# Both rings of split weights begin 64 bytes further up, at 64 modulo 128

## The chip, the cores and the metric

One core of one Trainium2 chip runs the whole program in one launch. The metric is the time of an execution on the device in microseconds, median of several runs. Engines are named as in the profile: PE is TensorE (PEld its loads of stationary tiles), ACT ScalarE, DVE VectorE, POOL GpSimd, SP the engine that issues most of the DMAs.

## What is computed

Three transformer layers on 512 tokens of width 1024, in fp32. The first layer has 16 extra tokens (528 in all) and is made of two gated feed-forward networks of width 2816, the first on 528 tokens, the second on 512, around a mixer:

```python
f = swiglu(rmsnorm(h, g1), w_gate, w_up, w_down)     # silu(h @ w_gate) * (h @ w_up) @ w_down
h = h + 0.5 * rmsnorm(f, g2)
m = hybrid_mixer(rmsnorm(h, g3), w_in, ...)          # stick-breaking and latent attention, gated
h = h + rmsnorm(m, g4)
f = swiglu(rmsnorm(h, g5), w_gate2, w_up2, w_down2)
h = h + 0.5 * rmsnorm(f, g6)
```

The other two layers have a mixer each (a recurrence with an mLSTM; attention in a window of 128), a feed-forward network of width 3072 with a convolution of 3 taps, and a gate with a projection of a second input `p`. In nearly all of it the work is products of an activation of 512 or 528 tokens with a weight matrix of 1024 or some 3000 rows.

## The kernel before

**Products.** Activations lie transposed: 128 features on the partitions, tokens along the free axis, so that a weight tile of 128 x 128 is the stationary operand and a row of 512, 264 or 256 tokens the moving one. To keep fp32's precision each operand is split into a high part rounded to the type `float32r` and a low part, the remainder, and each product is three matmuls (`mm3`, L304 to L308): high x high, high x low, low x high. The loads of the stationary tiles run beside the matmuls.

**Rings.** Weights stream through three rings of 4 slots of 1024 columns (4096 bytes per partition): SP's DMAs fill `wraw`, ScalarE copies a slot to `whi` (`split_hi`, L292), GpSimd subtracts to get `wlo` (`split_lo`, L300 and L301), TensorE reads both. Each slot is handed on by semaphores: `raw_landed`, `hi_done`, `lo_done`, `chunk_used`. All stages of the program take their weights from these rings, in one order of chunks (`STREAM`). A 128 x 128 tile is 512 bytes of a slot, so stationary tiles in the rings are at multiples of 512 bytes from the ring's start.

**Places.** All tiles are put by hand into one arena, by their offset from `base0`, which is rounded to a multiple of 64. `o_raw`, `o_hi`, `o_lo` are the rings, `o_h` the residual stream `h`, `o_x` the normalized activation (`xh`, `xl`), `o_big` and `o_tmp` all else; the later offsets are sums on the earlier. All offsets of rings and areas are multiples of 128 before. Where an address is given modulo 128 below, it is counted from `base0`. What a moving tile's address is beside the ring's depends on the stage:

- Stages on 512 tokens (second feed-forward network, both later layers) have rows of 2048 bytes (`xh512`, `hid2h`, `mixh`, `ayh`, `x6h`): all moving tiles are at 0 modulo 128. An exception is `yh`, `yl` (L216) in the product `hyout`, at 16.
- Stages of the first network and of the mixer's input `win` have rows of 528 tokens, 2112 bytes, or of 264 tokens, 1056 bytes (`hid1h`, `f1gutops`): moving tiles are at 0, 32, 64 and 96 in turn.
- Where values are projected (L2171 to L2173, latent attention; L2573 to L2575, mLSTM), the ring is the moving operand and the activation the stationary one.
- `hyif` has tiles of 36 columns, 144 bytes.

**The gate/up stages** (`s_gate_up`, L756 and after; `f1gu` on 528 tokens with `H == 2`, `f2gu` on 512 with `H == 1`). After some plain turns a pair of row blocks is computed with 7 products instead of 8 (`product`, `two` in the TensorE part): operands are sums of weight quarters and of activation quarters, 4 column tiles each, 3 matmuls per tile. There are 18 such units in `f1gu` (264 columns) and 16 in `f2gu` (256 columns). The sums' high and low parts, `oph` and `opl`, are written over the rings `whi` and `wlo` themselves: tile `jj` of 512 columns is half a slot. In `f2gu` they begin 64 bytes further up than the ring. The last tile's end then lies beyond the half slot in which it begins, so that the first writes of ScalarE (`hi_first`, `hi45`) wait for one chunk more to be used than in `f1gu` (`free_after`, L981). ScalarE's order there is `hi12`, `hi_first`, the `silu` of the last plain turn, `hi45`, `hi6`, `high`, `seed_y`; `seed_y` (L1016) copies one bank of sums to another, on which TensorE's third product of the unit goes on.

Of the kernel before, what the change touches and what calls it, by code (L numbers as in the profile page):

```python
# [16 lines left out]
F32R = mybir.dt.float32r  # L17
# [4 lines left out]
P = 128  # L22
# [71 lines left out]
def program(nc, d, out):  # L94
    with ExitStack() as ctx:
# [22 lines left out]
        def at(name, off, shape, dt=F32):  # L118

            n = 4 * int(np.prod(shape[1:]))  # L120
            assert off + n <= 56800 * 4, (name, off, n)
            return nc.alloc_sbuf_tensor_at(name, shape, dt, offset=base0 + off, align_bytes=4)


        o_raw, o_hi, o_lo = 0, 16384, 32768
        o_h = 49152
        o_x = o_h + 4 * DT * TK
        o_big = o_x + 8 * DT * TK
        o_tmp = o_big + 98304
# [626 lines left out]
        def s_gate_up(name, xn, gain, n, summed, o_floor, o_fifth, plain):  # L756
            base = BASE[name]
            H = 2 if n == TK else 1
# [21 lines left out]
            hr = at(name + "hr", o_lo_hid, [P, 2 * FF1T, w2])  # L780
            tops = at(name + "tops", o_big + 24 * n, [P, 4, 2, 4, w2], F32R)
            topr = at(name + "topr", o_big + 24 * n, [P, 4, 2, 4, w2])
            o_op = 0 if H == 2 else 64
            oph = at(name + "oph", o_hi + o_op, [P, 7, 512], F32R)
            opl = at(name + "opl", o_lo + o_op, [P, 7, 512], F32R)

            def pair(ap):

# [2 lines left out]
            def val(p, a, k):  # L791

                j, c = p
                return a * c + k if j is None else 2 * a * j + (a * c + k)
# [4 lines left out]
            def opening(p, c):  # L799

                return p[0] is None and p[1] == c

            def landed(eng, p, second):
                j, c = p
                r = base // RING + plain + c // 2 + 1
                eng.wait_ge(*raw_landed[2 * (c % 2) + second](16 * r if j is None else 16 * j + 16 * r))

            def raw(p, second):
                s = 2 * (p[1] % 2) + second
                return wraw[:, s, :].rearrange("p (a q) -> p a q", a=2)  # L810
# [149 lines left out]
            def act(act):  # L960
# [20 lines left out]
                def free_after(p, k, chunk):  # L981
                    if opening(p, 0):
                        act.wait_ge(*chunk_used(base + 4 * plain - 4 + chunk))
                    else:
                        act.wait_ge(*prod(val(p, 7, k - 7)))
# [5 lines left out]

                def hi_first(p):
                    landed(act, p, 0)
                    free_after(p, 4, 2 if H == 2 else 3)
                    act.activation(oph[:, 0:4:3, :], raw(p, 0), ACT.Copy).then_inc(hi_done.s, 1)

                def hi45(p):
                    act.wait_ge(*sums(val(p, 4, 4)))
                    free_after(p, 6, 3 if H == 2 else 4)
                    act.activation(oph[:, 4:6, :], ssum[:, 2:4, :], ACT.Copy).then_inc(op_high.s, 1)  # L1000

                def hi6(p):
# [35 lines left out]
                def two(p, before, after):  # L1038
                    if before:
                        silu(before)  # L1040
                    hi6(p)
                    if opening(p, 0):
                        high(act, plain - 1)
                    seed_y(p)
                    keep_fifth(p)
                    seed_z(p)
                    hi12(after)
                    hi_first(after)
                    hi45(after)
                for j in range(plain - 1):  # L1050
                    if 4 * j + 8 < 4 * plain:
                        split_hi(act, base, 4 * j + 8)
                        split_hi(act, base, 4 * j + 9)
                    high(act, j)
                    if 4 * j + 8 < 4 * plain:
                        split_hi(act, base, 4 * j + 10)
                        split_hi(act, base, 4 * j + 11)
                    if H == 1 and j == plain - 2:
                        hi12((None, 0))
                        hi_first((None, 0))  # L1060
                    opened(act, j + 1)
                if H == 2:
                    hi12((None, 0))
                    hi_first((None, 0))
                hi45((None, 0))
                two((None, 0), None, (None, 1))
                two((None, 1), (None, 0), (None, 2))
# [2621 lines left out]
        set_eps()  # L3689
        summed = s_load()  # L3690
        led = s_gate_up("f1gu", "n1", "ffn1_pre", TK, summed, B + 92928, B + 95040, PLAIN["f1gu"])
        ple = PlePart(0, (o_x + 8448, o_x + 12544, o_tmp + 4224, B + 92928), (4, 5, 6, 7))
        parts = s_out("f1dn", (6, 6, 5, 5), rhs_hid(TK), TK, 2, led[:3], f, ple, ready=led[3])
# [4 lines left out]
        parts = s_out("wout", (8,), lambda kt, i: (mixh[:, kt, :], mixl[:, kt, :]), T, 4, None, f_mix, ple, led)  # L3698
        summed = s_post_raw("mix_post", T, 1.0, f_mix, parts, "n3", "ffn2_pre", ple, {2: 7, 3: 8})
        led = s_gate_up("f2gu", "n3", "ffn2_pre", T, summed, B + 45056, B + 94208, PLAIN["f2gu"])  # L3700
        ple = PlePart(2, (o_x + 9216, o_x + 13312, B + 45056, B + 94208), (3, 5, 1, 6))
        parts = s_out("f2dn", (6, 6, 5, 5), rhs_hid(T), T, 2, led[:3], f512, ple, ready=led[3])
# [200 lines left out]
```

## Time and profile before

| | |
|---|---|
| median of 3 runs | 2483.31 us (2483.14 to 2483.47) |
| the profiled execution | 2483.6 us |
| its span, first to last instruction | 2481.8 us |
| TensorE busy | 2461.1 us, 13516 matmuls |
| VectorE, ScalarE, GpSimd busy | 1415.2, 1045.7, 986.5 us |
| HBM traffic | 91 GB/s over the span |

How to read it: the duration of a matmul in the profile is that of one alone, from its start to its modelled end; those of a stream overlap, so that the distance between starts is what a matmul costs. In a table of windows the count holds each instruction that touches the window. The words "stationary" and "moving" follow the names in a row: `PS<-xh,whi` writes the sums `PS` from the moving tile `xh` and the stationary tile `whi`.

### The profile page before, as it was taken

What the parts mean: (1) busy time and instruction counts of PE and PEld (TensorE: products, weight loads), DVE (VectorE), ACT (ScalarE), POOL (GpSimd) and SP (SyncE); (2) the same over time, 40 slices, a digit from 0 to 9 for tenths busy, and PEclk for the clock granted to TensorE, in tenths of its full rate; (3) what the DMA queues carried; (4) which work ended last, traced back from release to release, by engine and by line L of the source; (5) the groups of instructions that cost most, each with busy time, mean ns of one, the idle gap of its engine ahead of it and who ended that gap; (6) DMA issues with size and microseconds to landing.
All of it is one profiled execution on the core that took longest, in us unless ns stands there. A gap on an engine that the chain in (4) does not pass through costs nothing.

```text
span 2481.8 us, 37092 instructions
## 1 busy us (share of the span) xinstructions
PE 2461.1 (99%) x13516; PEld 2070.7 (83%) x13516; DVE 1415.2 (57%) x1904; ACT 1045.7 (42%) x1566; POOL 986.5 (40%) x729
## 2 busy tenths in 40 slices
PE   9999999999999999999999999999999999999999
PEld 9999999957777789988776788888887678888887
DVE  7988114376446679931696656653355845665213
ACT  5556224375334455542574322232244842322222
POOL 3001553303224430055352655554453055555443
PEclk9999999999999999999999999999999999999999
DMA  4333333202112233333321323222232223222322
GB/s 163 109 103 94 109 102 102 80 1 60 60 60 90 97 102 110 106 116 103 102 94 43 102 93 101 93 97 98 93 128 82 64 85 102 94 100 94 110 93 85
DMA packets 72764, 230.97 MB, mean 93 GB/s; under 512 B 9361, under 2 KB 9745, under 8 KB 72658
## 3 DMA queue, kind: packets, MB, share of 16 engines
q1 hardware_dynamic: 64704, 216.27, 26.8%
q10 hardware_dynamic: 7954, 13.26, 1.7%
q8 instruction: 69, 1.13, 0.2%
q14 instruction: 37, 0.30, 0.0%
HBM read 220.58 MB, written 5.24 MB: 91 GB/s over the span
## 4 chain that ended last, share of the span: by engine, by line
PE 94%; DVE 4%; ACT 1%; issue 1%; DMA 0%; POOL 0%; SPq 0%; DVEq 0%; ACTq 0%
PE PS L306 24%; PE PS L308 24%; PE PS L307 23%; PE PS L895 5%; PE PS L897 4%; PE PS L896 4%; PE PS L2297 1%; DVE ast__155 L3569 0%; PE PS L1939 0%; PE PS L2323 0%; PE PS L1920 0%; PE PS L2958 0%; PE PS L2309 0%; PE PS L2969 0%; PE PS L3542 0%
## 5 line engine op out<-in xcount | busy, mean ns | idle before, releaser
L300 POOL TENSOR_TENSOR wlo<-wraw,whi 128x512 fp32r<-128x512 f32 (+2 forms) x351 | 462.3, 1317 | 1425.0 <-ACT whi L292 1424.9
L306 PE MATMUL PS<-xh,whi 128*128 128x512 f32 (+1 forms) x1672 | 621.1, 371 | 1.6 <-POOL wlo L301 0.8
L308 PE MATMUL PS<-xh,wlo 128*128 128x512 f32 (+1 forms) x1672 | 614.1, 367 | 0.0
L307 PE MATMUL PS<-xl,whi 128*128 128x512 f32 (+1 forms) x1672 | 613.8, 367 | 0.0
L292 ACT ACTIVATE whi<-wraw 128x1024 fp32r<-128x1024 f32 (+2 forms) x351 | 351.2, 1002 | 592.5 <-PE PS L308 578.9
L301 POOL TENSOR_TENSOR wlo<-wraw,whi 128x512 fp32r<-128x512 f32 (+2 forms) x351 | 524.7, 1495 | 0.0
L306 PEld LDWEIGHTS PS<-xh,whi 128*128 128x128 f32 x1672 | 313.4, 187 | 58.0 <-issue 2.2
L308 PEld LDWEIGHTS PS<-xh,wlo 128*128 128x128 f32 x1672 | 313.4, 187 | 52.6
L307 PEld LDWEIGHTS PS<-xl,whi 128*128 128x128 f32 x1672 | 313.5, 187 | 52.3 <-issue 1.4
L306 PE MATMUL PS<-hid2h,whi 128*128 128x512 f32 x560 | 218.4, 390 | 0.0
L307 PE MATMUL PS<-hid2l,whi 128*128 128x512 f32 x560 | 217.9, 389 | 0.0
L308 PE MATMUL PS<-hid2h,wlo 128*128 128x512 f32 x560 | 217.9, 389 | 0.0
L1544 DVE TENSOR_TENSOR h<-PS,h 128x512 f32<-128x512 f32 x24 | 16.6, 691 | 205.2 <-PE PS L308 205.2
L1360 DVE TENSOR_TENSOR gp<-PS,rb_up 128x1024 f32<-128x1024 f32 x24 | 29.4, 1224 | 174.1 <-PE PS L308 174.1
L1647 DVE TENSOR_SCALAR f<-PS 128x528 f32<-128x528 f32 (+1 forms) x16 | 11.2, 700 | 204.6 <-ACT sq L1631 193.4
L306 PEld LDWEIGHTS PS<-hid2h,whi 128*128 128x128 f32 x560 | 105.1, 188 | 22.6 <-DVE h L1544 0.8
L307 PEld LDWEIGHTS PS<-hid2l,whi 128*128 128x128 f32 x560 | 105.1, 188 | 22.0 <-issue 0.2
L308 PEld LDWEIGHTS PS<-hid2h,wlo 128*128 128x128 f32 x560 | 105.1, 188 | 21.9
L550 ACT ACTIVATE xh<-h,vec 128x512 fp32r<-128x512 f32 (+1 forms) x64 | 46.3, 727 | 154.5 <-DVE h L1544 107.0
L1370 DVE SCALAR_TENSOR_TENSOR gc<-gp,vec,gc 128x512 f32<-128x512 f32 x96 | 110.9, 1213 | 0.0
L306 PE MATMUL PS<-hid1h,whi 128*128 128x264 f32 x352 | 100.3, 285 | 0.0
L307 PE MATMUL PS<-hid1l,whi 128*128 128x264 f32 x352 | 100.3, 285 | 0.0
(558 smaller groups left out, 5033.9 us busy)
## 6 DMA issues: line engine op xcount, KB each, us to landing
wraw<-w_up_dram SPq DMA_DIRECT2D x96, 512.0 KB, 3.2
wraw<-w_dn_dram SPq DMA_DIRECT2D x48, 512.0 KB, 3.2
wraw<-w_f2gu_dram SPq DMA_DIRECT2D x44, 512.0 KB, 3.3
wraw<-w_f1gu_dram SPq DMA_DIRECT2D x41, 512.0 KB, 3.2
wraw<-w_hyin_dram SPq DMA_DIRECT2D x24, 512.0 KB, 3.2
wraw<-w_win_dram SPq DMA_DIRECT2D x18, 512.0 KB, 3.2
wraw<-w_gate_dram SPq DMA_DIRECT2D x16, 512.0 KB, 3.2
wraw<-w_pg_dram SPq DMA_DIRECT2D x16, 512.0 KB, 3.2
```

The lines of the kernel that those rows point to most:

```text
L292: act.activation(whi[:, s, 0:size], wraw[:, s, 0:size], ACT.Copy).then_inc(hi_done.s, 1)
L300: pool.tensor_tensor(wlo[:, s, 0:half], wraw[:, s, 0:half], whi[:, s, 0:half].bitcast(F32), ALU.subtract)
L301: pool.tensor_tensor(wlo[:, s, half:size], wraw[:, s, half:size], whi[:, s, half:size].bitcast(F32), ALU.subtract).then_inc(lo_done.s, 1)
L306: pe.matmul(out_, whi[:, s, a:b], xhi, start=start, stop=False, skip_group_check=True)
L307: pe.matmul(out_, whi[:, s, a:b], xlo, start=False, stop=False, skip_group_check=True)
L308: return pe.matmul(out_, wlo[:, s, a:b], xhi, start=False, stop=stop, skip_group_check=True)
L550: act.activation(dh[:, t, 0:n], h[:, t, 0:n], ACT.Copy, scale=v_(gain, t)).then_inc(high.s, 1)
L895: pe.matmul(o, oph[:, jj, a], high[:, kt, :], start=start and kt == 0, stop=False, skip_group_check=True)
L896: pe.matmul(o, oph[:, jj, a], low[:, kt, :], start=False, stop=False, skip_group_check=True)
L897: ins = pe.matmul(o, opl[:, jj, a], high[:, kt, :], start=False, stop=kt == 3, skip_group_check=True)
L1360: dve.tensor_tensor(gp[:, :, 2:T + 2], bank(0, 2), spread(rb_up, 1), ALU.mult).then_inc(g_read.s, 1)
L1370: ins = dve.scalar_tensor_tensor(gc[:, m, :], gp[:, m, tap:T + tap], vec[:, bass.ds(2 * j + (cw + FF2T * tap + m), 1)], gc[:, m, :], ALU.m ...
```

## The change

The two rings `whi` and `wlo` begin 64 bytes further up, at 64 modulo 128 (16448 and 32832). `wraw` stays. `h` and all that follows begin 128 bytes further up, so that all other tiles keep their place modulo 128. `oph` and `opl` begin where the rings begin in both gate/up stages: in `f1gu` they move with the rings, in `f2gu` they were at 64 already and have whole slots again, and ScalarE's two waits in `f2gu` are those of `f1gu`.

```diff
-        o_raw, o_hi, o_lo = 0, 16384, 32768
-        o_h = 49152
+        o_raw, o_hi, o_lo = 0, 16448, 32832
+        o_h = 49280
...
-            o_op = 0 if H == 2 else 64
-            oph = at(name + "oph", o_hi + o_op, [P, 7, 512], F32R)
-            opl = at(name + "opl", o_lo + o_op, [P, 7, 512], F32R)
+            oph = at(name + "oph", o_hi, [P, 8, 512], F32R)
+            opl = at(name + "opl", o_lo, [P, 8, 512], F32R)
...
                 def hi_first(p):
                     landed(act, p, 0)
-                    free_after(p, 4, 2 if H == 2 else 3)
+                    free_after(p, 4, 2)
...
                 def hi45(p):
                     act.wait_ge(*sums(val(p, 4, 4)))
-                    free_after(p, 6, 3 if H == 2 else 4)
+                    free_after(p, 6, 3)
```

## Rows read from the trace of the kernel before

**Rows 1.** The page, parts 1 and 2: busy time of the engines, granted clock in 40 slices.

```profile
PE 2461.1 (99%) x13516; PEld 2070.7 (83%) x13516; DVE 1415.2 (57%) x1904; ACT 1045.7 (42%) x1566; POOL 986.5 (40%) x729
...
PEclk9999999999999999999999999999999999999999
```

**Rows 2.** The page, part 4: the chain that ended last, by engine.

```profile
PE 94%; DVE 4%; ACT 1%; issue 1%; DMA 0%; POOL 0%; SPq 0%; DVEq 0%; ACTq 0%
```

**Rows 3.** Waits of TensorE over the span: us in total, times, longest.

```profile
PE PS L3526 <- DVE asx L3588: 2.8, 4, 1.0
...
PE PS L306 <- POOL wlo L301: 0.8, 1, 0.8
```

**Rows 4.** Groups of TensorE by form: count, then busy us and mean ns of one.

```profile
L306 PE MATMUL PS<-xh,whi 128*128 128x512 f32 x1312 | 516.8, 394 | 1.2 <-POOL wlo L301 0.8 <-DVE zh L2859 0.3
...
L306 PE MATMUL PS<-hid2h,whi 128*128 128x512 f32 x560 | 218.4, 390 | 0.0
...
L306 PE MATMUL PS<-xh,whi 128*128 128x264 f32 x352 | 101.1, 287 | 0.4 <-POOL wlo L434 0.3
```

**Rows 5.** Windows, TensorE alone: stretch, its length, busy us and count of matmuls.

```profile
core 0: us, PE busy (x), PEclk, DMA share, GB/s
60.00:240.00 180.00, 180.00 (x1486) 1.00 0.31 99
256.00:370.00 114.00, 114.00 (x934) 1.00 0.37 110
384.00:400.00 16.00, 16.00 (x71) 1.00 0.09 34
...
920.00:1060.00 140.00, 140.00 (x1236) 1.00 0.32 106
...
1383.00:1413.00 30.00, 30.00 (x130) 1.00 0.27 88
1440.00:1670.00 230.00, 230.00 (x1017) 1.00 0.29 98
...
2310.00:2420.00 110.00, 110.00 (x487) 1.00 0.29 97
```

**Rows 6.** Timeline of TensorE, hyif between hyin (start us, duration us, instruction).

```profile
1197.41 0.40 PE L306 MATMUL PS<-xh,whi 128*36 128x512 f32 x1
...
1198.12 0.40 PE L306 MATMUL PS<-xh,whi 128*128 128x512 f32 x1
...
1205.66 0.39 PE L306 MATMUL PS<-xh,whi 128*36 128x512 f32 x1
...
1206.34 0.39 PE L306 MATMUL PS<-xh,whi 128*128 128x512 f32 x1
```

**Rows 7.** Timeline of TensorE, the values of the latent attention, first and last.

```profile
597.21 0.39 PE L2172 MATMUL PS<-whi,cl 128*128 128x512 f32 x1
...
600.47 0.40 PE L2171 MATMUL PS<-whi,ch 128*16 128x512 f32 x1
```

**Rows 8.** Timeline of TensorE, projection of p behind a stall at 840 us.

```profile
840.51 0.40 PE L627 MATMUL PS<-ple_pl,ple_wh 128*128 128x512 f32 x1
...
842.37 0.39 PE L625 MATMUL PS<-ple_ph,ple_wh 128*128 128x512 f32 x1
...
845.09 0.39 PE L625 MATMUL PS<-ple_ph,ple_wh 128*128 128x512 f32 x1
```

**Rows 9.** Timelines of TensorE and of ScalarE, first operand products of f2gu.

```profile
913.21 0.28 PE L895 MATMUL PS<-xh,f2guoph 128*128 128x256 f32 x1
...
915.91 0.28 PE L897 MATMUL PS<-f2gutops,f2guopl 128*128 128x256 f32 x1
916.40 0.36 PE L895 MATMUL PS<-f2gutops,f2guoph 128*128 128x256 f32 x1 [0.21 <-ACT PS L1016]
...
913.46 1.06 ACT L1000 ACTIVATE f2guoph<-f2gussum 128x1024 fp32r<-128x1024 f32 x1 [3.43 <-PE PS L308]
...
915.90 0.36 ACT L1016 ACTIVATE PS<-PS 128x256 f32<-128x256 f32 x1
```

## The prediction

> **What bounds the kernel now.** I read the page first. TensorE is busy for 2461.1 of 2481.8 us, at the full granted clock in every slice [rows 1]; the chain that ended last is 94% TensorE [rows 2]. The waits of TensorE come next: the longest, on the attention's `asx`, sums to 2.8 us, and the only wait on the ring's `wlo` behind the first stage is 0.8 us [rows 3]. So no split, no DMA and no VectorE step sets the time. It is the number of products times the distance from one start to the next. The means in the groups (394 ns for 512 columns [rows 4]) are latencies of pipelined products and are of no use for this; the distance has to be made from starts. In the table of windows, where products alone run, I divide window plus one duration by the count [rows 5]:
> - tiles of 512 columns, moving rows 2048 bytes long and at 0 modulo 128 relative to the ring: (230 + 0.39) / 1017 = 226.5 ns, and (110 + 0.39) / 487 = 226.7 ns. From the starts it is 226.7.
> - 256 columns, `oph`/`opl` already at 64: (140 + 0.28) / 1236 = 113.5 ns.
> - 264 columns (rows of 1056 or 2112 bytes, so that tiles lie at 0, 32, 64 and 96): 180.28 / 1486 = 121.3 and 114.28 / 934 = 122.4 ns.
> - 512 columns with moving rows of 2112 bytes: 16.39 / 71 = 230.8 ns.
> - `yh`, `yl` at 16 modulo 128: 30.39 / 130 = 233.8 ns.
>
> Per column the first is 226.7 / 512 = 0.443 ns and the second 113.5 / 256 = 0.443 ns. That is the pivot of the prediction: a 256-column stage whose stationary tiles already lie at 64, beside moving tiles at 0, runs at exactly the rate of the 512-column stages with both at 0. No row of split products is faster. At this rate 264 columns would take 116.9 ns.
>
> **The change part by part.**
> *No instruction is added or removed.* The splits (351 on ScalarE, 702 on GpSimd) and their DMAs keep sizes, order and waits; only two waits of ScalarE in the second gate/up stage change. Should the splits' durations move a little with the address, TensorE does not see it, since it waits 0.8 us in all for them [rows 3].
>
> *Stages with regular 512-column tiles.* Their count, by the rows of forms and the code: 1312 triples of `xh`, less 32 of the `win` stage, 560 of `hid2` [rows 4], 96 `x6`, 64 `mix`, 64 `ay`, 32 each of `ysb`, `ym` and the values' products (L2573): 2160 triples, 6480 products. What does a stationary tile at 64 cost beside a moving tile at 0? Three places speak.
> - For nothing: in `hyif` the tiles are 36 columns, so they begin at 144 bytes times the index. The fifth starts at 576, which is 64 modulo 128; its three products take 1206.34 - 1205.66 = 0.68 us, 226.7 each. The second, at 144 (16 modulo 128), takes 0.71 us, 237 each [rows 6]. So the start of the stationary tile does matter, and 64 is a good one.
> - For nothing: the 256-column stage at 113.5 ns [rows 5].
> - Against: in the latent values (L2171 to L2173) the moving tile is the ring at 0 and the stationary ones are `ch`, `cl` at 64, 64, 64, 64, 0, 64 (`ch4` and `cl`'s rows differ modulo 256). From 597.21 to 600.47 there are 14 products, 233 ns each [rows 7].
>
> The starts behind a stall reconcile them. In the projection at 840 us, all tiles at 0, the first 8 distances are (842.37 - 840.51) / 8 = 233 ns, and the next 12 are (845.09 - 842.37) / 12 = 226.7 [rows 8]. So the stream falls into step, where both addresses repeat from one product to the next, and stays out of it where they change: the values' tiles change, the `win` rows change (230.8), the regular stages don't. With the whole ring moved by 64, each stationary tile still repeats its neighbour's place (tiles are 512 bytes apart), so the stream should fall into step as before. Ends: below, 0, since nothing in these stages stands above the common rate; above, +6.3 ns per product by the values (233), which is rival 1. The 256-column stage, 113.5 against 226.7 / 2 = 113.35, would make it 0.15 x 6480 = +1 us. I take 0, the row with 512 columns and this very address.
>
> *Stages with irregular rows.* 264-column products: 352 triples of `xh` [rows 4] and as many of `hid1`, by the code's 44 x 8, and 18 x 7 x 4 x 3 = 1512 operand products: 1056 + 1056 + 1512 = 3624, at about 121.8 against 116.9 ns, so 4.9 ns x 3624 = 17.8 us is what could be had. But their moving tiles step through all multiples of 64 (or 32) in turn. A ring shifted by 64 meets the same sequence one step later. So the sum is 0; ends -17.8 us and, for a worse order, +1.5 ns each, +5.4 us. `yh`/`yl` (192 products, 233.8 - 226.7 = 7.1 ns, 1.4 us) start inside a 64-byte piece in both kernels: 0, with -1.4 as the end.
>
> *The second gate/up stage.* Its operands were already at 64, so their places to the moving tiles stay (modulo 256 the sign turns: the ring goes up 64, the tiles 128). 16 x 7 x 4 x 3 = 1344 products: 0. What changes is that `hi_first` and `hi45` wait for one chunk less. Now `hi45` waits until 913.46 and is followed by `hi6`, `high` and `seed_y` (915.90); TensorE is due at about 916.03 and starts at 916.40 [rows 9]. With `hi45` done long before, `high` can begin when VectorE's `up` ends, some 0.3 us sooner, and the stall of 0.37 us shrinks by that: -0.3 us. Behind it on ScalarE nothing waits longer. Next late would be TensorE itself.
>
> **Sum:** 0 + 0 + 0 - 0.3. The profiled execution took 2483.6 us, 1.8 more than its span and 0.3 above the median of 2483.31; so 2483.3 there, and 2483.0 on the median.
>
> A rule weighed: the Trainium skill, "TensorE: Matmul & The Clock Gate", step-by-step section, says that loading the next weights uses a read port of its own and takes nothing from the running product. By it no address of a weight could cost anything, and the sum would be 0 with no rival. The `hyif` row at 237 ns speaks against it.
>
> **The rivals.** A measurement here can tell about 0.2%, 5 us.
> 1. *Out of step (slower).* With stationary at 64 and moving at 0 the 512-column stream does not fall into step; every product costs what the values cost, 233 instead of 226.7: 6.3 x 6480 = +41 us, 2524. It decides from 5 / 6480 = 0.8 ns per product. For: rows 7. Against: `hyif` and the 256-column stage. 0.10.
> 2. *Only the 256-column stage loses (slower).* It has the shortest products, and its offset to the moving tiles changes sign. Out of step it runs at (915.91 - 913.21) / 23 = 117.4 ns [rows 9]; 3.9 x 1344 = +5.3 us, 2488. With it the irregular stages' +5.4: up to 2494. 0.14 together.
> 3. *The irregular stages gain (faster).* Half to all of the 17.8 + 1.4 us: 2474 to 2464. For: they are the only ones above the common rate, and the values of distance vary there between products. Against: all classes of place occur there already, none at the low rate. 0.21.
> 4. *The common rate is no floor (faster).* At the full granted clock, 2.4 GHz, 512 columns are 213.3 ns; 13.4 x 6480 = 87 us, 2396. Against: 0.443 ns per column at either place of the stationary tile, and for 36 columns of it too. 0.02.
> The same page gives a distance of N / 2.4 plus about 2.5 ns; by it 512 columns would take 215.8 ns, which no row of this trace shows.
> 5. *The change does not do what it says.* The base is rounded to 64, not 128; were it odd, ring and tiles would swap roles, and the distance between them be the same: no change in the time. Part of the forecast.
>
> **The numbers.** No change (2479 to 2487) 0.53, from the forecast; slower 0.10 + 0.14 = 0.24; faster 0.21 + 0.02 = 0.23. The range reaches down over half of rival 3's span and a bit more, to 2468, and up over rival 2, to 2492; outside are rival 1, rival 4 and the full form of rival 3.
>
> **What would show it.** Windows of 1440 to 1670 us with 1015 to 1018 products: in step; near 990: rival 1. The 264-column windows at 121 to 122.5 ns; at 117: rival 3. The 256-column window at 113.4; at 117: rival 2. The distance before 916.40 near 0.12 instead of 0.49 us: the ScalarE step. A count of products per window that differs in the regular stages, either way, makes the prediction wrong.

## The result, and the profile after

The change made the kernel slower: median 2503.4 us (2503.37 to 2503.63, 4 runs) against 2483.22 us (2482.82 to 2483.47, 4 runs), a ratio of 1.0082 with a 95% interval of 1.0064 to 1.0099. The profiled execution has a span of 2501.7 us, 19.9 more than before. Forecast was no change, 2468 to 2492.

The page of the kernel after, busy time and granted clock, against [rows 1]: the same number of matmuls at the same clock, and all of the added 20 us is TensorE's busy time.

```profile
PE 2481.6 (99%) x13516; PEld 2077.8 (83%) x13516; DVE 1418.8 (57%) x1904; ACT 1045.8 (42%) x1566; POOL 988.6 (40%) x729
...
PEclk9999999999999999999999999999999999999999
```

So it is the distance from one start to the next again. The same windows as in [rows 5], of the kernel after (stretch, its length, busy us and count of matmuls):

```profile
core 0: us, PE busy (x), PEclk, DMA share, GB/s
60.00:240.00 180.00, 180.00 (x1476) 1.00 0.31 99
256.00:370.00 114.00, 114.00 (x934) 1.00 0.36 109
384.00:400.00 16.00, 16.00 (x71) 1.00 0.09 34
920.00:1060.00 140.00, 139.97 (x1189) 1.00 0.33 107
...
1440.00:1670.00 230.00, 230.00 (x1007) 1.00 0.29 96
2310.00:2420.00 110.00, 110.00 (x482) 1.00 0.31 99
```

In the regular 512-column stretch (1440 to 1670 us) 1007 products touch the window instead of 1017, 230.39 / 1007 = 228.8 instead of 226.5 ns. The 256-column stretch has 1189 instead of 1236: 140.28 / 1189 = 118.0 instead of 113.5 ns. The 264-column operand products (60 to 240) have 1476 instead of 1486, 122.1 instead of 121.3 ns; `hid1` (256 to 370) and the `win` rows (384 to 400) have not changed by one product. The timeline of TensorE after shows how regular the 512-column loss is (start us, duration us, instruction):

```profile
1500.35 0.39 PE L306 MATMUL PS<-xh,whi 128*128 128x512 f32 x1
1500.58 0.39 PE L307 MATMUL PS<-xl,whi 128*128 128x512 f32 x1
1500.81 0.39 PE L308 MATMUL PS<-xh,wlo 128*128 128x512 f32 x1
1501.04 0.39 PE L306 MATMUL PS<-xh,whi 128*128 128x512 f32 x1
```

The three distances of a triple, from L306 on, are 226, 229 and 232 ns in whole nanoseconds of the trace (here 0.23, 0.23, 0.23), 687 ns a triple where it was 680, and it repeats so through the stage. The stream is in step, but in a dearer one. Both traces hold the same 13516 products in the same order, so the distances can be subtracted product by product. The 6480 regular products of 512 columns take 13.45 us more, the 1344 of 256 columns 5.32 us, the 1512 operand products of `f1gu` 1.12 us. Together that is 19.9 us, all by which the spans differ.

The lines of the second gate/up stage say something more. A stall here is a start that comes later than the stream's own distance. First operand products of `f2gu` after the change, up to the stall at the third unit product, and some after it:

```profile
915.80 0.28 PE L894 MATMUL PS<-xh,f2guoph 128*128 128x256 f32 x1
```
```profile
918.41 0.28 PE L896 MATMUL PS<-f2gutops,f2guopl 128*128 128x256 f32 x1
918.74 0.35 PE L894 MATMUL PS<-f2gutops,f2guoph 128*128 128x256 f32 x1
```
```profile
922.00 0.28 PE L894 MATMUL PS<-f2gutops,f2guoph 128*128 128x256 f32 x1
...
922.70 0.28 PE L894 MATMUL PS<-f2gutops,f2guoph 128*128 128x256 f32 x1
```

Between the first two rows there are 23 distances, (918.41 - 915.80) / 23 = 113.5 ns; behind the stall, 6 take 922.70 - 922.00 = 0.70 us, 117 ns. In the kernel before it is the other way round, 117.4 ns before the stall [rows 9] and 113.5 in the window behind [rows 5]. The places are the same all through a stage. So the stream has two rhythms there, and which of them it runs in can change at a stall; below I call that a draw.

### The profile page after: what moved, and what is told of

Its sections match the earlier page's. It is cut to its first block, busy times and chain, and to the rows that moved or that the text cites. A ratio compares the mean times of both kernels' runs of the same rounds, so it can differ in the third digit from the quotient of the medians.

```text
span 2501.7 us, 37092 instructions
## 1 busy us (share of the span) xinstructions
PE 2481.6 (99%) x13516; PEld 2077.8 (83%) x13516; DVE 1418.8 (57%) x1904; ACT 1045.8 (42%) x1566; POOL 988.6 (40%) x729
## 4 chain that ended last, share of the span: by engine, by line
PE 94%; DVE 3%; ACT 1%; issue 1%; DMA 0%; POOL 0%; SPq 0%; DVEq 0%; ACTq 0%
PE PS L306 24%; PE PS L308 24%; PE PS L307 23%; PE PS L894 5%; PE PS L896 5%; PE PS L895 5%; PE PS L2296 1%; DVE ast__155 L3568 0%; PE PS L1938 0%; PE PS L2322 0%; PE PS L1919 0%; PE PS L2957 0%; PE PS L2308 0%; PE PS L2968 0%; PE PS L3541 0%
## 5 line engine op out<-in xcount | busy, mean ns | idle before, releaser
L306 PE MATMUL PS<-xh,whi 128*128 128x512 f32 (+1 forms) x1672 | 622.8, 372 | 1.3 <-POOL wlo L301 0.8
L308 PE MATMUL PS<-xh,wlo 128*128 128x512 f32 (+1 forms) x1672 | 618.7, 370 | 0.0
L307 PE MATMUL PS<-xl,whi 128*128 128x512 f32 (+1 forms) x1672 | 615.9, 368 | 0.0
L306 PEld LDWEIGHTS PS<-xh,whi 128*128 128x128 f32 x1672 | 313.6, 188 | 59.4 <-issue 2.2
L307 PEld LDWEIGHTS PS<-xl,whi 128*128 128x128 f32 x1672 | 313.7, 188 | 56.6 <-issue 1.4
L308 PEld LDWEIGHTS PS<-xh,wlo 128*128 128x128 f32 x1672 | 313.6, 188 | 53.9
L308 PE MATMUL PS<-hid2h,wlo 128*128 128x512 f32 x560 | 220.3, 393 | 0.0
L306 PE MATMUL PS<-hid2h,whi 128*128 128x512 f32 x560 | 219.0, 391 | 0.0
L307 PE MATMUL PS<-hid2l,whi 128*128 128x512 f32 x560 | 218.8, 391 | 0.0
L307 PEld LDWEIGHTS PS<-hid2l,whi 128*128 128x128 f32 x560 | 105.1, 188 | 24.4 <-issue 0.2
L306 PEld LDWEIGHTS PS<-hid2h,whi 128*128 128x128 f32 x560 | 105.2, 188 | 23.5 <-DVE h L1543 0.8
L308 PEld LDWEIGHTS PS<-hid2h,wlo 128*128 128x128 f32 x560 | 105.2, 188 | 22.2
L308 PE MATMUL PS<-hid1h,wlo 128*128 128x264 f32 x352 | 100.4, 285 | 0.0
L307 PE MATMUL PS<-hid1l,whi 128*128 128x264 f32 x352 | 100.3, 285 | 0.0
```

The lines of the kernel that those rows point to most:

```text
L306: pe.matmul(out_, whi[:, s, a:b], xhi, start=start, stop=False, skip_group_check=True)
L307: pe.matmul(out_, whi[:, s, a:b], xlo, start=False, stop=False, skip_group_check=True)
L308: return pe.matmul(out_, wlo[:, s, a:b], xhi, start=False, stop=stop, skip_group_check=True)
```

## The experiments

All are the kernel before or after with other offsets; `ring` is the shift of `whi` and `wlo`, `tiles` that of `h` and all behind it, "distance" is the address of the stationary tile minus that of the moving one, reckoned modulo 256; where the ring is the stationary operand, that is ring minus tile. The ratios are against the kernel before as it ran beside the experiment; it has two values there, near 2483.2 and 2488.6 us (section on e8), so that windows decide more than ratios.

### What the offset of oph alone did: e1

```diff
-            o_op = 0 if H == 2 else 64
+            o_op = 0                      # ring 0, tiles 0, ScalarE's waits as after
```

> Rings and tiles where they were before, but oph and opl of f2gu begin at the ring's start (0 modulo 128) and ScalarE waits as in the changed kernel. All theories: the 512-column stages stay at 226.7 ns. Theory D (what counts is the distance from moving to stationary tile modulo 256; 0 and +64 fall into step, -64 does not): the 256-column stage at distance 0 stays at 113.4 ns, 2483 us. Rival P (the 256-column stage is in step at +64 alone): 117 to 118 ns there, 2489 us.

Measured: 2491.19 us (2490.7 to 2491.69, 8 runs), ratio 1.0018 (1.0007 to 1.0029). Its window of the 256-column stage:

```profile
920.00:1060.00 140.00, 140.00 (x1167) 1.00 0.30 103
```

140.28 / 1167 = 120.2 ns, and each start in the stage's steady part is 120.0 ns from the last. Theory D's guess for this stage is wrong, and so is the figure of rival P. What is new: 0, the best distance at 512 columns (226.7 ns here as before), is dear at 256. All 8 executions lie within 1 us; the two values of the kernel before are gone. The 512-column products are as before with ScalarE's waits of the kernel after, so these waits have no part in the loss.

### Which places count: e2, e3, e4, e9

```diff
e2  -        o_h = 49152                      +        o_h = 49280            # oph in f2gu at 64, as before
e3  -        o_h = 49280                      +        o_h = 49408            # from the kernel after
e4  -  o_hi, o_lo = 16448, 32832              +  o_hi, o_lo = 16512, 32896    # from the kernel after
e9  -  o_hi, o_lo, o_h = 16448, 32832, 49280  +  16576, 32960, 49408          # from the kernel after
```

> The kernel before with all that follows the rings 128 bytes further up: ring minus tile is -128 (modulo 256), and -64 in the 256-column stage, the rings stay at 0. Theory D (distance modulo 256): 256-column stage 117.8 ns as in the changed kernel (+5.9 us); the 512-column stages at -128 were not seen yet, 226.7 or above. Rival M (only places modulo 128 count, and ring at 64 is bad by itself): everything as before, 2483 us. Rival A (what counts is that the tiles went up by 128): 512 columns at 229 ns and 256 at 117.8 ns, near 2503 us.

> The changed kernel with the tiles 256 bytes up instead of 128: the same places modulo 128, the distance ring minus tile is +64 instead of -64 modulo 256. Theory D: as before, 226.7 and 113.4 ns, 2483 us. Rival M (modulo 128): as the changed kernel, 229 and 117.8 ns, 2503 us. Rival A (tiles' own place modulo 256): as before, 2483 us.

> Rings and tiles together 128 bytes up, distance 0, oph at the ring's start. Theory D and rival M: as e1_op_at_ring, 512 columns at 226.7 ns. Rival A (tiles' own place modulo 256): 512 columns at 229 ns, near 2500 us.

> Ring 192 and tiles 256 bytes up: the changed kernel's distance of -64, but every moving tile where it was before modulo 256 and the ring at 192. Theory D (the distance modulo 256 alone): 229.0 ns at 512 columns, 117.8 at 256, as the changed kernel, 2503 us. Rival A (the ring's or the tiles' own place counts too): other numbers, by a microsecond or more.

Measured: e2 2524.2 us (2 runs: 2523.35, 2525.09), ratio 1.015 (1.0116 to 1.0184); e3 2526.8 us (2 runs: 2524.05, which is the profiled one, and 2529.59), 1.016 (1.0118 to 1.0202); e4 2491.26 us (8 runs), 1.0018 (1.0007 to 1.003); e9 2503.56 us (2503.27, 2503.84), 1.0064 (1.0044 to 1.0084). Windows of e2 (distance 128, oph -64), with 233.2, 118.3 and 231.9 ns:

```profile
920.00:1060.00 140.00, 139.67 (x1186) 1.00 0.30 104
...
1440.00:1670.00 230.00, 230.00 (x988) 1.00 0.27 95
2310.00:2420.00 110.00, 110.00 (x476) 1.00 0.29 101
```

of e3 (distance +64, oph +64), with 233.4, 114.0 and 233.4 ns:

```profile
920.00:1060.00 140.00, 139.77 (x1230) 1.00 0.31 107
...
1440.00:1670.00 230.00, 230.00 (x987) 1.00 0.26 94
2310.00:2420.00 110.00, 110.00 (x473) 1.00 0.29 97
```

of e4 (distance 0, both up 128), with 120.1 and 226.8 ns:

```profile
920.00:1060.00 140.00, 140.00 (x1168) 1.00 0.30 103
...
1440.00:1670.00 230.00, 230.00 (x1016) 1.00 0.28 96
```

and of e9 (distance -64 as after, the tiles where they were modulo 256), with 229.0 and 118.1 ns:

```profile
1440.00:1670.00 230.00, 230.00 (x1006) 1.00 0.29 96
920.00:1060.00 140.00, 139.97 (x1188) 1.00 0.32 107
```

e9 gives the kernel after to the nanosecond, down to the triple's 226, 229 and 232, and e4 gives e1's time. So the place of the tiles by themselves doesn't count, nor that of the ring; rival A is out. e3 has the same places modulo 128 as the kernel after, and 233.4 against 228.8 ns: modulo 128 is not enough, rival M is out. The distance decides, theory D, but its guess that +64 was good for all was false. At 512 columns: 0 gives 226.7, -64 gives 228.9, 128 gives 232 to 233 and +64 gives 233.3 ns.

The sign can be read within single runs as well, from a stage in which the roles are swapped. Where the mLSTM projects its values, the ring is the moving operand and the activation the stationary one, so that the kernel after is at +64 there and e3 at -64. After, then e3:

```profile
1345.44 0.40 PE L2572 MATMUL PS<-whi,xh 128*128 128x512 f32 x1
...
1348.94 0.39 PE L2572 MATMUL PS<-whi,xh 128*128 128x512 f32 x1
```
```profile
1347.75 0.39 PE L2572 MATMUL PS<-whi,xh 128*128 128x512 f32 x1
...
1351.87 0.39 PE L2572 MATMUL PS<-whi,xh 128*128 128x512 f32 x1
```

15 distances of the kernel after take 3.50 us, 233.3 ns each; 18 of e3 take 4.12 us, 228.9 ns. In the regular 512-column stages, where the ring is stationary, these two kernels have the same two prices the other way round. So it is stationary minus moving that counts, with its sign, and not which area lies higher.

### One ring alone: e5

```diff
-        o_raw, o_hi, o_lo = 0, 16448, 32832
-        o_h = 49280
+        o_raw, o_hi, o_lo = 0, 16384, 32960
+        o_h = 49408
```

> Ring of high parts at distance 0 from the tiles (modulo 256), ring of low parts at -64, tiles 256 bytes up. Theory S (each load of a stationary tile costs by its own distance): of three products, the one beside which the low tile is loaded (high x low part, L307) takes about 229 ns, the others 226.7; 7 us above before. Rival C (the three are one rhythm, and any change of distance between two loads breaks it): all three above 226.7, 230 to 236 ns as in the latent values, near 2510 us or more.

Measured: 2516.97 us (1 run), windows of e5:

```profile
1440.00:1670.00 230.00, 230.00 (x996) 1.00 0.29 95
920.00:1060.00 140.00, 139.96 (x1188) 1.00 0.32 104
```

230.39 / 996 = 231.3 ns for all three products together; by line they are 229.2 (L306), 230.6 (L307) and 233.5 (L308), all spread, over 224 to 241 ns between them. With two of the three products at the best distance it is dearer than with all of them at -64. Theory S is out: the three are one rhythm (rival C), though the first of them, at 229.2, lies a little under rival C's 230.

### Is it the number of columns: e6 and e7

```diff
-    ins = mm3(pe, PS3[:, first_bank + t % 2, :], s, q * P, (q + 1) * P, yh_, yl_, ...)
+    for i in range(2 if nl == 3 else 1):            # dn0 and dn1 alone
+        w = slice(256 * i, 256 * i + 256) if nl == 3 else slice(0, 512)
+        ins = mm3(pe, PS3[:, first_bank + t % 2, w], s, q * P, (q + 1) * P, yh_[:, w], yl_[:, w], ...)
```

> The kernel before with each 512-column product of the two stages dn0 and dn1 made as two of 256 columns (1152 become 2304), ring and tiles at distance 0. Theory N (which distance is in step depends on the number of columns alone: 0 for 512, +64 for 256): 120.0 ns each, +13.3 ns x 1152 = +15 us, 2498 us. Rival G (it was the gate/up stage itself, its sums, seeds or the copies into the ring, that made distance 0 dear at 256 columns): 113.4 ns each, 2483 us.

> e3 (ring 64, tiles 256 bytes up, distance +64) with dn0 and dn1 in halves of 256 columns. Theory N: 113.4 ns each, so two take 226.7 where one of 512 columns took 233.3: 7.6 us less than e3's 2522 to 2527 although 1152 matmuls more. Rival G: 116.7 ns or more each, no less than e3.

Both kernels leave out the first terms of the first half's sums, so they are of use for their times alone; the number, the shapes and the places of the products are as said. Measured: e6 2498.22 us, e7 2525.36 us (1 run each). A window inside dn1 of e6, then of e7:

```profile
2320.00:2400.00 80.00, 80.00 (x669) 1.00 0.30 92
```
```profile
2340.00:2420.00 80.00, 80.00 (x709) 1.00 0.35 106
```

e6: 80.28 / 669 = 120.0 ns at distance 0. e7: 80.28 / 709 = 113.2 ns at +64, two of them 226.4 ns where e3's one product of 512 columns takes 233.3. Same stage, same tiles, same engines around: the number of columns decides which distance is good, theory N, and rival G is out. e6's time is as forecast (+15 us on 2483.2; its `f2gu` ran at 113.3 ns, as in the trace of before). e7 gained less than forecast, because dn0 ran for part of its length at 117.8 ns. Its first 431 distances are 113.3; two products of another form (L1522) then break the stream, and all behind them are 117.8:

```profile
1710.00:1740.00 30.00, 30.00 (x267) 1.00 0.34 106
1760.00:1830.00 70.00, 70.00 (x597) 1.00 0.30 92
```

30.28 / 267 = 113.4 and 70.28 / 597 = 117.7 ns, in a stage that has nothing of the gate/up stage. Its `f2gu` ran at 117.8 ns as well, at the very distance at which e3's main part ran at 113.3.

### Two rhythms at 256 columns: e8, e13, e14, e15

The kernel before, too, showed two values once it was run often: of 25 executions beside e9 to e12, 10 lie between 2482.9 and 2483.8 and 15 between 2488.2 and 2489.2 us, none between. Beside all experiments together it is 41 executions of 89 at the faster value. e8 is the first run whose profile caught the slower one with the rings and `oph` where they are before.

```diff
-        yh = at("yh", B + 49296, [P, 8, T], F32R)
-        yl = at("yl", B + 65680, [P, 8, T], F32R)
+        yh = at("yh", B + 49408, [P, 8, T], F32R)
+        yl = at("yl", B + 65792, [P, 8, T], F32R)
...
```

(xc, rgi, rgt, mnum, mden, macc1, qkf and zh, which share that memory, go up by 112 as well. `yh` and `yl` stand at 16 modulo 128, which is 144 modulo 256; the "16 modulo 256" of the expectation is a slip.)

> The kernel before with yh and yl (and the tiles that share their memory) 112 bytes further up, from 16 to 0 modulo 256. Theory: the 192 products of hyout fall from 233.3 to 226.7 ns, -1.3 us, 2482.0 us. Rival (their cost has another reason): no change.

Measured: 2481.42 to 2482.33 us in 5 executions and 2487.11 to 2487.77 in 7; before beside it 2482.62 to 2483.51 in 7 and 2487.93 to 2489.14 in 10. By medians within each value it is 1.2 and 1.1 us faster, as forecast; the ratio over all, 0.9993 (0.9984 to 1.0003), cannot tell that. In the timeline of e8, `hyout`:

```profile
1400.43 0.39 PE L306 MATMUL PS<-yh,whi 128*128 128x512 f32 x1
...
1401.11 0.39 PE L306 MATMUL PS<-yh,whi 128*128 128x512 f32 x1
```

three products take 0.68 us, 226.7 ns each instead of 233.8 in the window of [rows 5]. And its 256-column window:

```profile
920.00:1060.00 140.00, 140.00 (x1190) 1.00 0.32 103
```

140.28 / 1190 = 117.9 ns, in an execution of 2487.77 us. Product by product the stage takes 5.4 us more than in the trace of before, which is the gap between the two values. In e8 distances are 118 up to the first stall, 113 from there to the second, and 118 from there to the last unit; in the profile of before it is 118, 118, 113, in that of the kernel after 113, 118, 118. A window between the first and the second stall holds 44 products in before and then 47 in e8:

```profile
917.00:922.00 5.00, 5.00 (x44) 1.00 0.30 105
```
```profile
917.00:922.00 5.00, 5.00 (x47) 1.00 0.30 105
```

In the eleven traces with `f2gu` at +64 or -64, before, after and e15 among them, no stream changes its rhythm without a break: the longest runs over 1235 products in one and the same. The breaks at which it does change can be small, in the trace of before one start that came 31 ns late. A stream keeps its rhythm until a break, and each break draws again, by no rule that these runs show.

```diff
e13 -            o_op = 0 if H == 2 else 64     +            o_op = 0 if H == 2 else 192      # on e8
```

> e8 (yh, yl at 0) with f2gu's oph and opl 192 instead of 64 bytes into the ring: distance -64 as in the changed kernel, the 512-column stages untouched. Theory R (at +64 and at -64 alike the 256-column stage has a rhythm of 113.3 and one of 117.8 ns, drawn anew at each stall; the changed kernel's first 23 distances are 113.3): some executions at 2482, some at 2487 us. Rival (at -64 the 113.3 rhythm does not outlast a stall): all at 2487 us.

Measured: 6 executions between 2481.89 and 2482.28 us and 6 between 2487.03 and 2488.2. The profiled one is of the second kind, 117.8 ns throughout; for the first kind the rhythm of 113.3 ns is inferred from the time, which is e8's faster value. So at -64 the 113.3 ns rhythm holds as well as at +64: theory R.

```diff
e14                  hi6(p)
-                    if opening(p, 0):
-                        high(act, plain - 1)
                     seed_y(p)
                     keep_fifth(p)
+                    if opening(p, 0):                   # in f2gu alone, on e8
+                        high(act, plain - 1)
```

> e8 with ScalarE's high of the last plain turn behind seed_y and keep_fifth in f2gu, so that the third operand product of the first unit no longer waits 0.4 us. Theory R: the rhythm of the first 23 products (117.8 ns in the profiles of before and of e8) then goes on to the next stall, at the end of the first unit; if that one goes too, all executions take one value, 2487 us if it is the slow rhythm. Rival (a stall has no part in it): two values as before, 2481.5 and 2487.2 us.

Measured: 2483.11 to 2483.35 us in 4 executions, 2488.02 to 2489.01 in 8. The first stall went, and the slow rhythm of the first 23 distances went on at 117 to 119 through the whole first unit, as theory R has it. But the next stall grew. VectorE's `low` (`hid2l`) waits for ScalarE's late `high`, starts 1.14 us later than in e8, and all of VectorE's chain behind it up to `f2guhr`, for which TensorE waits, is later by as much. VectorE in e8 and in e14, then TensorE in e14:

```profile
916.42 1.22 DVE L1101 TENSOR_TENSOR hid2l<-f2gupr,hid2h 128x1024 fp32r<-128x1024 f32 x1
```
```profile
917.56 1.22 DVE L1103 TENSOR_TENSOR hid2l<-f2gupr,hid2h 128x1024 fp32r<-128x1024 f32 x1 [1.21 <-ACT hid2h L958]
```

```profile
921.53 0.28 PE L897 MATMUL PS<-xh,f2guopl 128*128 128x256 f32 x1
923.35 0.36 PE L895 MATMUL PS<-f2gutops,f2guoph 128*128 128x256 f32 x1 [1.54 <-DVE f2guhr L1191]
```

1.8 us from the one start to the next. This execution runs at 117.8 on both sides of it; that the faster four changed their rhythm there is inferred from the two values that remain. Some 1.2 us is lost on e8. A stage without any stall was not reached, so whether it would have one value stays open.

> The changed kernel unaltered, in enough executions to see its values. Theory R (256-column rhythm drawn at a stall, both at -64): besides 2503.4 us some executions at 2497.8 us (5.6 less). Rival (its own stalls always draw the slower rhythm): all within 0.5 us of 2503.4 us, and 5.6 us of the change's 20 us are its own in every execution.

The kernel after, unaltered: 2503.49, 2503.43 and 2503.32 us, and 2498.07 and 2498.40 us. Theory R again. So of the 20.2 us of the first comparison some 5.2 were no doing of the change: there before had drawn the fast rhythm in all 4 runs and after the slow one in all 4. Rhythm for rhythm the change costs 2498.2 - 2483.2 = 15.0 or 2503.4 - 2488.6 = 14.8 us, close to the 14.6 us that the traces give for the 512-column products and those of `f1gu` together.

### Other offsets of oph: e10, e11, e12

```diff
e10, e11, e12 -            o_op = 0 if H == 2 else 64     +            o_op = 128, 32, 96      # on e8, both stages; ScalarE's waits 3 and 4 in both
```

> e8 (yh, yl at 0) with oph and opl 128 bytes into the ring in both gate/up stages. 256 columns at distance 128 were not seen yet: seen are 120.0 at 0, 117.8 at -64, 113.4 or 117.8 at +64. Theory T (the stage has two rhythms at +64, and which of them it takes differs from execution to execution): a distance with one rhythm gives one time in all executions, 2481.9 us if it is at 113.4, 2487 us at 117.8, 2490 us at 120. For f1gu's 264 columns: 4.3 ns above the common rate at 0, 5.3 at -64, 5.7 at +64; here between 4 and 7 ns, up to +3.5 us.

> e8 with oph and opl 32 bytes into the ring, so that their tiles start in the middle of a 64-byte piece. If only whole pieces count, 256 columns cost what 0 or +64 cost (120.0, or 113.4 and 117.8); if a started piece counts as one more, each load reads 9 instead of 8 and the stage is at or above 120, 2490 us or more.

> e8 with oph and opl 96 bytes into the ring. As e11_op_32: between what +64 and what 128 give, or above 120.0 ns if a started piece costs by itself. If it is 113.4 ns in all executions, this is the version that beats both kernels: 2482 us and one value of the time.

Measured, 10 executions each: e10 2488.56 to 2490.41 us, e11 2489.25 to 2490.13, e12 2488.68 to 2489.70; ratios 1.001 (1.0001 to 1.002) for all three. Windows of e10, e11 and e12:

```profile
940.00:1060.00 120.00, 120.00 (x1013) 1.00 0.31 103
```
```profile
940.00:1060.00 120.00, 120.00 (x1016) 1.00 0.31 103
```
```profile
940.00:1060.00 120.00, 120.00 (x1014) 1.00 0.31 103
```

120.28 us over the counts is 118.7, 118.4 and 118.6 ns; at 128 the distances spread over 115 to 122 within a unit, in all units alike. None reaches 113.3, so no version with one fast value was found. e10 has no single value either, against theory T: 6 executions lie between 2488.56 and 2488.8 and 4 between 2489.66 and 2490.41, and only one of the first kind was profiled. Tiles that start at 32 or 96 cost less than the 120.0 ns of distance 0, which refutes the "one more piece" of e11's expectation.

## Why the prediction was wrong

*What bounds the kernel* held: the time is the count of products times their distance, splits and DMAs stayed hidden, and the whole loss is in TensorE's busy time.

*The step that failed* is the one for regular 512-column tiles, "I take 0, the row with 512 columns and this very address". It rested on two rows. The `hyif` row is three products in the middle of a stream that was in step at distance 0; it shows that one tile off by 64 does not break that rhythm, not what a stream costs in which all tiles are off. Nor does it single out 64: of the eight tiles of `hyif` the sixth begins at 720 bytes, 80 modulo 128, and takes 0.68 us as well:

```profile
1208.38 0.39 PE L306 MATMUL PS<-xh,whi 128*36 128x512 f32 x1
...
1209.06 0.39 PE L306 MATMUL PS<-xh,whi 128*128 128x512 f32 x1
```

The other was the equality of 0.443 ns per column in the 512-column stages at 0 and the 256-column stage at 64, which I took to mean that both places are good for both. e1, e3, e6 and e7 show that they are good for one each: 256 columns at 0 take 120.0, 512 columns at +64 take 233.3 ns. The term of 0 measured 2.1 to 2.2 ns per product, 13.45 us in all. That alone carries the time out of the range: with the faster rhythm in `f2gu` the kernel after takes 2498.2 us, and the range ended at 2492.

*"Fall into step as before"* was right as far as it went: in the regular stages of the kernel after the stream does fall into step (687 ns, triple after triple). Wrong was that there is one step; each distance has its own rhythm and price. Rival 1 had the place and the direction right, and its price, taken from the values of the latent attention at 233 ns, was three times too high for the change's distance. At +64 (e3) it would have been exact, 233.3 ns and 2524 us, but by luck: the tiles of that row stand at -64, -64, -64, +64, 0 and +64 modulo 256, and the mean of the prices found for these is 230.0 ns, so 3 of its 233 are not the distance's.

*The sign.* I noted that modulo 256 the ring goes up 64 and the tiles 128, and gave it no weight at 512 columns. It decides between 228.9 and 233.3 ns.

*The second gate/up stage.* Rival 2's 117.4 ns came true in number, and is not the change's doing: it is the second rhythm, which the kernel before has in 15 of 25 executions too. The evidence lay in [rows 9] and [rows 5], where 23 distances before the stall are 117.4 and those behind 113.5; I took it for a stream not yet in step. In all 4 runs of the first comparison before had the faster rhythm and after the slower, which put 5.2 us on the result by chance; a 0 for this term would have been right without it. The step for ScalarE's waits was about right, for a forecast gain of 0.3: that stall went from 0.49 us between starts to 0.33 in the trace of the kernel after, where TensorE came 0.1 us sooner to it by its faster rhythm, and to 0.22 in e15, where TensorE's rhythm before it was that of before:

```profile
918.72 0.28 PE L896 MATMUL PS<-f2gutops,f2guopl 128*128 128x256 f32 x1
918.94 0.36 PE L894 MATMUL PS<-f2gutops,f2guoph 128*128 128x256 f32 x1
```

*The irregular stages.* "The same sequence one step later" held for `hid1` and `win`, whose windows have the same counts. It failed for `f1gu`'s operand products, 0.7 to 0.8 ns each, 1.1 us in all; why, no run shows. e10 to e12 put them at 1486, 1471 and 1480 products in the window, where before has 1486, and none gains.

*The rule weighed.* By the sentence that loading the next weights takes no read bandwidth from the running product (the Trainium skill, "TensorE: Matmul & The Clock Gate", step-by-step section) no address of a weight should cost anything. Here one does. At 256 columns the stationary tiles alone were moved, and the distance went from 113.3 to 120.0 ns (e1, with ScalarE's waits) and to 118.7 (e10). At 512 columns the moving tiles alone were moved in e2, which gave 5.8 ns more. That it is the reading that collides, no run shows.

## What to carry to other kernels

In this kernel, with loads of 128 fp32r columns beside every matmul, the place of the stationary tile relative to the moving one is worth up to 3% at 512 columns (226.7 to 233.3 ns) and 6% at 256 (113.3 to 120.0), and the good place depends on the number of columns: choose it per stage and by the distance between starts, with both addresses repeating from product to product. A place that is good in one stage says nothing of another with other columns. Compare executions, not medians, when a 256-column stage is in the program: its rhythm is drawn at stalls of TensorE, and a comparison of four with four can be off by the draw, here by 5 of 20 us.

## What the runs showed of the hardware

Distances from start to start, in ns, means of the undisturbed stretches, all at full granted clock:

| stationary minus moving tile | 512 columns | 256 columns |
|---|---|---|
| 0 | 226.7 | 120.0 |
| -64 | 228.9 | 113.3 or 117.8 |
| +64 | 233.3 | 113.3 or 117.8 |
| 128 | 232 to 233 | 118.7 |
| +32 | not run | 118.4 |
| +96 | not run | 118.6 |
| high parts 0, low parts -64 (e5) | 231.3 | 117.8 |

The distances in bytes that were tried are 0, -64, -128, -192 for 512 columns and 0, +32, +64, +96, +128, +192, -64, -192 for 256; the table reads them modulo 256. At 256 columns that is borne out: +64 and -192 gave the same two rhythms, and so did -64 and +192, as far as times tell. At 512 columns no run tells modulo 256 from modulo 512. `yh`, at 144 modulo 256, took 233.2 ns and takes 226.7 at 0 (e8). What in the chip makes the rhythms, and what picks one of the two at a stall, stays open. The best version that was run is e8, the kernel before with `yh` and `yl` aligned, 1.1 to 1.2 us under it in either rhythm.
